# A fused transformer/SSM layer on eight cores: the RMS norm factor applied after the wide input projections instead of before them

## What was changed

The wide chunks get the high and low halves of the input times the norm weight, without the factor of the token: ScalarE writes hH from xloc with the weight as scale, VectorE forms hL in one operation, and B's first unit (first_unit) starts on each feature tile as it is ready. Squares go to ScalarE and GpSimd, whole tokens at once; their sum and the dt product run in four column groups of TensorE (step_sum, step_dtm), each on a quarter of the tokens, dt as one plain float32 product in place of three. The roots, four rows of tokens, are spread to all partitions by a product with ones (step_rsb). The factor is multiplied in where a chunk is copied from PSUM, which VectorE now does for all kinds. ownh is normed by GpSimd. The long VectorE chain for dt is cut in three and put behind chunks 3 to 5, the cumulative sums (dt2) stand one chunk later, the gathers oH and oL behind the second g chunk. The sums of squares for the grouped norm and the norm of the mixed rows are first added up by GpSimd, so TensorE does 1 and 2 products in place of 4 and 8.

```diff
-NORM = ((0, CH // 2), (CH // 2, CH), (CH, 2 * CH), (2 * CH, LT))
+PIECES = ((0, CH // 2), (CH // 2, CH), (CH, 2 * CH), (2 * CH, LT))
+PIECE_OF = {0: (0, 1), 1: (2,), 2: (3,)}
+QC = SEQ // 4
+Q4 = QC + DS
...
-ON_DVE = "zgqbaouvd"
-TAKEN = []
-_n = {"act": 0, "dve": 0}
-for _c in CHUNKS:
-    _e = "dve" if _c[0] in ON_DVE else "act"
-    _n[_e] += 1
-    TAKEN.append((_e, _n[_e]))
 TAKES = [[q] for q in range(NC)]
+TAKES[0], TAKES[1], TAKES[2] = [], [], [0, 1, 2]
...
-_at(chunk_of("B", 0), "dt1")
-_at(chunk_of("C", 1, False), "own")
-_at(chunk_of("C", 1) + 1, "dt2")
-_at(chunk_of("C", 1) + 1, "rload", 0)
-_at(chunk_of("C", 1) + 1, "rload", 1)
+_at(2, "rsb")
+_at(2, "dtm")
+_at(2, "ownh")
+_at(3, "dt1")
+for _i in range(3):
+    _at(3 + _i, "dt1v", _i)
+_at(chunk_of("g", 1), "own")
+_at(chunk_of("C", 1) + 2, "dt2")
+_at(chunk_of("C", 1) + 2, "rload", 0)
+_at(chunk_of("C", 1) + 2, "rload", 1)
...
-STEPS = [("sum", 0), ("sum", 1), ("sum", 2), ("dtc", 0), ("sum", 3)]
+STEPS = []
 for _q in range(NC):
-    if 1 <= _q < 3:
-        STEPS.append(("dtc", _q))
+    if _q == 2:
+        STEPS.append(("sum",))
...
-            sp.dma_start(ones, t["consts"][:, P:2 * P]).then_inc(ones_in, 16)
             sp.dma_start(par[:, :], t["par"]).then_inc(par_in, 16)
-            for c in range(len(NORM)):
-                sp.dma_start(xloc[:, :, normed(c)], t["x_loc"][:, :, normed(c)]).then_inc(x_in[c], 16)
-                if c == 1:
+            for c in range(len(PIECES)):
+                sp.dma_start(xloc[:, :, piece(c)], t["x_loc"][:, :, piece(c)]).then_inc(x_in[c], 16)
+                if c == 0:
+                    load_unit(0)
+                elif c == 2:
                     sp.dma_start(wdt[:, :], t["w_dt"]).then_inc(wdt_in, 16)
-                elif c == 2:
-                    load_unit(0)
+                    sp.dma_start(ones, t["consts"][:, P:2 * P]).then_inc(ones_in, 16)
+            load_unit(1)
             sp.dma_start(consts[:, 0:P], t["consts"][:, 0:P]).then_inc(const_in, 16)
             sp.dma_start(consts[:, 2 * P:], t["consts"][:, 2 * P:]).then_inc(const_in, 16)
-            for u in range(1, RAW):
-                if u == RAW - 1:
-                    sp.wait_ge(ss_mm, 2 * len(NORM))
+            for u in range(2, RAW):
...
+            for c in range(len(PIECES)):
+                pool.wait_ge(x_in[c], 16)
+                half = xloc[:, KD // 2:KD, piece(c)]
+                pool.tensor_tensor(sq[1][:, :, piece(c)], half, half, ALU.mult).then_inc(sq_pool, 1)
+            pool.wait_ge(wdt_in, 16)
+            pool.wait_ge(par_in, 16)
+            pool.tensor_tensor(wdtn[:, :].rearrange("p (k h) -> p k h", k=KD), wdt[:, :].rearrange("p (k h) -> p k h", k=KD),
+                               norms[:, 0:KD].unsqueeze(2).to_broadcast([P, KD, SH]), ALU.mult).then_inc(wdtn_done, 1)
+            for i in range(1, SPL - 1):
+                low_part(pool, SPLIT_UNITS[i])
+            pool.wait_ge(ss_mm, 1)
             pool.memset(craw[0][:, :], 0.0).then_inc(pads, 1)
             pool.memset(craw[1][:, :], 0.0).then_inc(pads, 1)
-            pool.wait_ge(wdt_in, 16)
-            pool.tensor_copy(wdtH[:, :], wdt[:, :]).then_inc(wdt_hi, 1)
-            pool.wait_ge(wdt_hi, 1)
-            pool.tensor_tensor(wdtL[:, :], wdt[:, :], wdtH[:, :].bitcast(F32), ALU.subtract).then_inc(wdt_split, 1)
-            low_hidden(0)
-            low_hidden(1)
-            low_part(pool, SPLIT_UNITS[0])
-            low_hidden(2)
-            low_hidden(3)
-            for i in range(1, SPL - 1):
-                low_part(pool, SPLIT_UNITS[i])
-            pool.wait_ge(xn_done, KD * len(NORM))
-            pool.tensor_copy(ownh[:, :, 0:P], xloc[:, :, OWN0:SEQ:RES])
-            pool.tensor_copy(ownh[:, :, P:NO], xloc[:, :, SEQ:LT]).then_inc(ownh_done, 1)
+            def step_ownh():
+                for n, (dst, src) in enumerate(((slice(0, P), slice(OWN0, SEQ, RES)), (slice(P, NO), slice(SEQ, LT)))):
+                    w = dst.stop - dst.start
+                    pool.tensor_tensor(ownh[:, :, dst], xloc[:, :, src], norms[:, 0:KD].unsqueeze(2).to_broadcast([P, KD, w]), ALU.mult).then_inc(own_w, 1)
+                    pool.wait_ge(own_w, n + 1)
+                    pool.wait_ge(rs_ev, 2)
+                    ins = pool.tensor_tensor(ownh[:, :, dst], ownh[:, :, dst], rs[:, src].unsqueeze(1).to_broadcast([P, KD, w]), ALU.mult)
+                ins.then_inc(ownh_done, 1)
...
+            def step_y(p):
+                g, m = divmod(p, XT)
+                if m:
+                    pool.wait_ge(ysq_done, p + 1)
+                    if m > 1:
+                        pool.wait_ge(ysq_sum, (XT - 1) * g + m - 1)
+                    pool.tensor_tensor(ysq[:, 0, :], ysq[:, 0, :], ysq[:, m, :], ALU.add).then_inc(ysq_sum, 1)
...
-            def step_sum(c):
-                if c == 0:
-                    pe.wait_ge(ones_in, 16)
-                for half in range(2):
-                    if half == 1 and c < 2:
-                        pe.wait_ge(sq_dve, c + 1)
-                    else:
-                        pe.wait_ge(sq_act, c + 1 if c < 2 else 2 * c - 1 + half)
-                    for k in range(KD // 2):
-                        mm = pe.matmul(X[c][:, 0:width(c)], ones, sq[half][:, k, 0:width(c)], start=half == 0 and k == 0,
-                                       stop=half == 1 and k == KD // 2 - 1)
-                    mm.then_inc(ss_mm, 1)
-            def step_dtc(c):
-                pe.wait_ge(wdt_split, 1)
-                dst, cols = X[c][0:SH, 0:CH], columns(c)
-                n = next(i for i, (_, hi) in enumerate(NORM) if hi == cols.stop)
-                order = [*range(KD // 2, KD), *range(KD // 2)]
-                for k in order:
-                    if k == KD // 2:
-                        pe.wait_ge(hL_pool, 2 * n + 1)
-                    elif k == H_POOL:
-                        pe.wait_ge(hL_dve, n + 1)
-                    elif k == 0:
-                        pe.wait_ge(hL_pool, 2 * n + 2)
-                    wh, wl = wdtH[:, k * SH:(k + 1) * SH], wdtL[:, k * SH:(k + 1) * SH]
-                    pe.matmul(dst, wh, hH[:, k, cols], start=k == order[0], stop=False)
-                    pe.matmul(dst, wh, hL[:, k, cols], start=False, stop=False)
-                    mm = pe.matmul(dst, wl, hH[:, k, cols], start=False, stop=k == order[-1])
+            def step_sum():
+                pe.wait_ge(ones_in, 16)
+                pe.wait_ge(sq_act, len(PIECES))
+                pe.wait_ge(sq_pool, len(PIECES))
+                for whole in range(2):
+                    for k in range(KD):
+                        for g in range(4):
+                            dst, cols = quarter(g, whole)
+                            mm = pe.matmul(X[0][32 * g:32 * g + 32, dst], ones[:, 0:32], sq[k // 4][:, k % 4, cols], start=k == 0, stop=k == KD - 1)
+                mm.then_inc(ss_mm, 1)
+            def step_rsb():
+                for i in range(2):
+                    pe.wait_ge(m4_done, i + 1)
+                    mm = pe.matmul(X[1 + i][:, :].rearrange("p (g n) -> p g n", g=2), ones, m4[:, 2 * i:2 * i + 2, 0:QC], start=True, stop=True)
+                    if i:
+                        mm = pe.matmul(X[3][:, 0:DS], ones, m4[:, 0, QC:Q4], start=True, stop=True)
+                    mm.then_inc(rb_mm, 1)
+            def step_dtm():
+                pe.wait_ge(wdtn_done, 1)
+                for whole in range(2):
+                    for k in range(KD):
+                        for g in range(4):
+                            dst, cols = quarter(g, whole)
+                            mm = pe.matmul(X[4][32 * g:32 * g + 32, dst], wdtn[:, k * SH:(k + 1) * SH], xloc[:, k, cols], start=k == 0, stop=k == KD - 1)
                 mm.then_inc(dt_mm, 1)
...
+            def first_unit(q):
+                pe.wait_ge(w_lo0, 1)
+                for c in PIECE_OF[q]:
+                    dst = U[q][:, PIECES[c][0] - q * CH:PIECES[c][1] - q * CH]
+                    for k in range(KD):
+                        pe.wait_ge(hL_done, KD * c + k + 1)
+                        wh, wl = wH[0][:, k * P:(k + 1) * P], wL[0][:, k * P:(k + 1) * P]
+                        pe.matmul(dst, wh, hH[:, k, piece(c)], start=k == 0, stop=False)
+                        pe.matmul(dst, wh, hL[:, k, piece(c)], start=False, stop=False)
+                        mm = pe.matmul(dst, wl, hH[:, k, piece(c)], start=False, stop=k == KD - 1)
+                mm.then_inc(mm_done, 1)
...
-                pe.wait_ge(ysq_done, XT * (g + 1))
+                pe.wait_ge(ysq_sum, (XT - 1) * (g + 1))
                 behind(gs_sqrt, "g")
-                sums(ysq, XT).then_inc(gs_mm, 1)
+                sums(ysq, 1).then_inc(gs_mm, 1)
...
-                def square(c, half):
+                def square(c):
                     act.wait_ge(x_in[c], 16)
-                    if c:
-                        act.wait_ge(ss_mm, 2 * c - 1 + half)
```

(157 more changed lines are left out.)

134 lines of the change are left out of this document (55 added, 79 removed).

## What the kernel has to compute

```python
def rmsnorm(x, w):
    xf = x.astype(jnp.float32)
    y = xf * lax.rsqrt(jnp.mean(xf * xf, axis=-1, keepdims=True) + RMS_EPS)
    return (y * w.astype(jnp.float32)).astype(x.dtype)

def layer(x, kv_past, conv_prev, ssm_prev, p):
    h = rmsnorm(x, p['pre_mix_norm'])            # D_MODEL = 1024
    u = h @ p['w_in']
    qkv, z, xbc, dt_raw, gate_raw = split_in(u)
    ...                                          # three attention groups on qkv, merged: a_out
    conv_in = jnp.concatenate([conv_prev.astype(x.dtype), xbc], axis=1)
    ...                                          # conv of width 4 + silu -> xs, bm, cm
    dt = jax.nn.softplus(dt_raw.astype(jnp.float32) + p['dt_bias'].astype(jnp.float32))
    ...                                          # y, s_new = ssd_chunked(xs, dt, a, bm, cm, s0)
    y = gated_group_rmsnorm(y.reshape(b, l, D_INNER).astype(x.dtype), z, p['ssd_norm'])
    mixed = (gate_a * (a_out @ p['w_attn_out']) + gate_b * (y @ p['w_ssd_out'])) @ p['w_out']
    x = x + rmsnorm(mixed, p['post_mix_norm'])
    h2 = rmsnorm(x, p['pre_ffn_norm'])
    gu = h2 @ p['w_up']
    f = (jax.nn.silu(gu[..., :D_FF]) * gu[..., D_FF:]) @ p['w_down']
    return x + rmsnorm(f, p['post_ffn_norm']), ...
```

## The kernel as it stood

| | |
|---|---|
| median of 3 runs | 829.55 us (828.62 to 843.56) |
| profiled execution | 827.83 us, span of its slowest core 825.6 us |
| TensorE busy, in the span | 784.6 us (95%) |
| VectorE / ScalarE / GpSimd busy | 370.3 (45%) / 322.8 (39%) / 147.8 us (18%) |
| stage of the convolution and scan, 100 to 430 us | TensorE 324.7 of 330 us, VectorE 217.4, ScalarE 179.5, GpSimd 48.2 |
| first products for dt (L749 to L751) | 72 matmuls, in three runs of 24 |
| chunk matmuls (L817 to L819 wide, L813 narrow) | the first wide one at 41.66 us |

### One profiled run, no edit

How to read it: one execution, slowest core, us unless ns; L and a number is a source line. 1 busy time by engine, 2 the same in 40 slices (tenths; PEclk the granted TensorE clock), 3 DMA queues, 4 the chain that set the end, 5 groups by cost and what they waited for, 6 DMA issues and landing times. The chain is left out here.

```text
span 825.6 us, 15198 instructions; the slowest of 8 cores (816.8 to 825.6 us)
## 1 busy us (share of the span) xinstructions
PE 784.6 (95%) x6323; PEld 754.7 (91%) x6323; DVE 370.3 (45%) x736; ACT 322.8 (39%) x626; POOL 147.8 (18%) x72
## 2 busy tenths in 40 slices
PE   2798999999999999999999999999999998999996
PEld 2488999999999999999999999999999997999996
DVE  1748487657666567665665100123341255111112
ACT  2547564555545474546545322454221312000100
POOL 1481121121211112121002243634100001000001
PEclk9898999999999999999999999999999998999998
DMA  7701323423432423221346322995678684888880
GB/s 201 242 30 52 117 77 128 127 79 135 146 129 55 150 64 91 79 77 52 86 108 173 109 77 67 303 292 192 182 238 261 215 286 147 271 281 291 281 254 28
DMA packets 46420, 127.45 MB, mean 154 GB/s; under 512 B 4736, under 2 KB 17824, under 8 KB 46240
## 3 DMA queue, kind: packets, MB, share of 16 engines
q1 hardware_dynamic: 45872, 125.32, 48.5%
q10 hardware_dynamic: 480, 1.16, 0.4%
HBM read 122.02 MB, written 11.16 MB: 161 GB/s over the span
## 5 line engine op out<-in xcount | busy, mean ns | idle before, releaser
L817 PE MATMUL ps<-hH,wH 128*128 128x344 f32 (+3 forms) x672 | 217.5, 324 | 0.0
L819 PE MATMUL ps<-hH,wL 128*128 128x344 f32 (+3 forms) x672 | 211.7, 315 | 0.0
L818 PE MATMUL ps<-hL,wH 128*128 128x344 f32 (+3 forms) x672 | 211.5, 315 | 0.0
L514 POOL TENSOR_TENSOR wL<-wraw,wH 128x1024 fp32r<-128x1024 f32 x48 | 117.7, 2452 | 410.0 <-ACT wH L508 410.0
L1411 DVE SCALAR_TENSOR_TENSOR cacc<-craw,par,cacc 128x1035 f32<-128x1035 f32 (+1 forms) x72 | 106.8, 1484 | 53.4 <-ACT cacc L1188 51.7
L817 PEld LDWEIGHTS ps<-hH,wH 128*128 128x128 f32 x672 | 126.9, 189 | 2.6
L818 PEld LDWEIGHTS ps<-hL,wH 128*128 128x128 f32 x672 | 126.9, 189 | 0.1
L819 PEld LDWEIGHTS ps<-hH,wL 128*128 128x128 f32 x672 | 126.8, 189 | 0.0
L813 PE MATMUL ps<-mixs,wraw 128*128 128x136 f32 x832 | 101.6, 284 | 3.6 <-DVE mixs L1670 3.5
L813 PEld LDWEIGHTS ps<-mixs,wraw 128*128 128x128 f32 x832 | 100.1, 194 | 4.4 <-issue 3.2
L813 PE MATMUL ps<-ownh,wraw 128*128 128x136 f32 x704 | 89.1, 281 | 0.0
(11 more groups left out here) (268 smaller groups left out, 1048.3 us busy)
## 6 DMA issues: line engine op xcount, KB each, us to landing
wraw<-w_stream_dram SPq DMA_DIRECT2D x186, 512.0 KB, 4.5
dr<-cum_scr SPq DMA_DIRECT2D x16, 328.0 KB, 3.6
xloc<-x_loc_dram SPq DMA_DIRECT2D x2, 1376.0 KB, 19.5
vraw<-cache_dram SPq DMA_DIRECT2D x9, 256.0 KB, 10.2
kt<-keys_dram SPq DMA_DIRECT2D x4, 512.0 KB, 6.8
kvs_out<-cache_dram SPq DMA_DIRECT2D x2, 992.0 KB, 7.8
xloc<-x_loc_dram SPq DMA_DIRECT2D x2, 688.0 KB, 12.2
sT<-state_ssm_dram SPq DMA_DIRECT2D x16, 64.0 KB, 3.4
```

The costliest lines, as they stand in the source:

```text
L514: eng.tensor_tensor(wL[u % RAW][:, :], wraw[u % RAW][:, :], wH[i % SPL][:, :].bitcast(F32), ALU.subtract).then_inc(w_lo, 1)
L817: pe.matmul(bank(q), wh, sH[:, k, lo:hi], start=k == 0, stop=False)
L818: pe.matmul(bank(q), wh, sL[:, k, lo:hi], start=False, stop=False)
L819: mm = pe.matmul(bank(q), wl, sH[:, k, lo:hi], start=False, stop=end)
```

## A guess before measuring

The prediction took TensorE, busy 95% of the span, to bound the kernel, with time won at the start. Gains of 18, 4 and 2 us against 5 us for copies: 829.5 - 24 + 5, about 810.5 us, range 799 to 821.

## Measured

Slower: a run takes 2.1% more time than it did.

The changed kernel took 843.07 us (median of 4 runs, 841.36 to 851.03) beside 829.09 us for the kernel before: ratio 1.0207, 95% interval 1.0161 to 1.0253. Some executions of any kernel are slower with the cores of one die at a lower clock, and the ratio compares only the others, so it is not that of the two medians. The changed kernel is slower; whether by more than 2% the interval leaves open. The profiled execution took 842.97 us, its slowest core a span of 841.1 us.

What follows compares the result with a forecast made beforehand.

Steps and rivals of the forecast that it cites:

- The start: Ahead of the C products: C should start near 44 us, not 62, a gain of 18 us.
- the 36 assumed: VectorE's 32 operations for hL at the start need about 18 us plus waits for data, ending near 36 us.
- the 4 us assumed: Sums of squares at the start: about 4 us if four column groups of TensorE overlap; the same for dt.
- Root, reciprocal and spreading: Behind the end of hL at the start, ahead of C: about 3 us.
- The wait for the decays: Behind the first C products: the 2.6 us wait and the half clock behind it should mostly go, minus 4 us.
- The copies: VectorE takes over 68 copies of 0.44 us and 32 for keys; banks may come free late, plus 5 us.
- The sums of the later norms: Later norms: 18 sums saved on TensorE, minus 2 us.
- The other side of the forecast: VectorE copies stall TensorE 1.5 us or more in each of 16 pairs, about 832 us; over 2% slower had chance 0.03.

## Looking back

### Why the prediction was wrong

The forecast was 810.5 us, 2.3% faster; measured were 843.07 us, 2.1% slower. The main cause of the slowdown: VectorE, which now multiplies and copies every wide chunk out of PSUM in the order of its one queue, has 27 us more to do in the scan stage (256.0 us beside 229.2 with the copies on ScalarE) and releases TensorE late. The forecast's 5 us for this was too small, because it weighed only whether banks come free. With the wide copies put back on ScalarE as plain copies, the factor left out, the kernel took 1.0036 times the kernel before in place of 1.0207. Two further losses came from the new order of VectorE's work, 1.1% for the chain of dt and 1.0% for the gathers. Against the forecast the largest gap lies earlier: at the first z chunk it had 22 us gained, and 0.4 were. Point by point:

**The start, said to gain 18 us by bringing the C products from 62 to 44 us: right in kind, half in size.** They began at 53.1. VectorE ended hL at 33.8 us, earlier than the 36 assumed. The sums took the 4 us assumed, but ran to 37.2 us, and the working (36, then 3 and 4) has no place for them behind hL, nor for the last B chunk, which waits behind them: 4.1 us. Root, reciprocal and spreading were put at 3 us and held TensorE for 5.9 (41.2 to 47.1); dt was put at 4 us and took 6.05, its first part at half clock. Both stand behind a collision of VectorE and GpSimd, told below. On core 3 of the same execution, where m was made without it, the last B chunk ended at 39.9, dt began at 41.87 and took 4.2 us at full clock, and C began at 46.0.

**The wait for the decays, said to go and give 4 us: wrong, it grew from 2.6 to 10.5 us.** With the half clock behind it this used up the gain of the start: at the first z chunk the 9.3 us gained were 0.4. The chain was taken as coming earlier by itself because dt comes earlier. VectorE's timeline of the changed kernel shows that it does not:

```profile
53.24 0.43 DVE L1346 TENSOR_TENSOR dt<-ps,r 128x264 f32<-128x264 f32 x1 [2.25 <-PE ps L764]
55.41 5.97 DVE L1413 SCALAR_TENSOR_TENSOR cacc<-craw,par,cacc 128x1035 f32<-128x1035 f32 x3 [1.73 <-ACT cacc L1179]
...
62.13 0.42 DVE L1373 COPY dv<-ps 128x256 f32<-128x256 f32 x1
...
73.71 2.36 DVE L1413 SCALAR_TENSOR_TENSOR cacc<-craw,par,cacc 128x523 f32<-128x523 f32 x3
...
77.46 0.31 DVE L1399 TENSOR_SCALAR du<-du 128x288 f32<-128x288 f32 x1
```

dt is scaled at 53.7 us, but the chain's first read of it is at 62.1, where before it was at 62.6, behind three taps of the first B row that before stood behind the chain; the taps of C and copies lie inside it. TensorE had no chunk left ahead of the decays from 67.3 us on. With the chain in one piece and those taps behind it, the products with the decays began at 66.7 us in place of 77.8 and the kernel took 1.0092 times the kernel before. The diff showed the new order plainly; it was read as a way to free banks and not as a delay.

**The copies, put at 5 us: they cost 14.** The forecast weighed banks: TensorE has two chunks of slack, so a late copy should seldom stop it. It did not; no wait names the copy of a chunk. It stops for tiles of the scan further back in VectorE's queue. The same place in the scan, VectorE before and after, then TensorE before and after:

```profile
139.77 0.50 DVE L1440 TENSOR_SCALAR dr<-dr 128x656 f32<-128x656 f32 x1
140.19 0.35 DVE L1490 SCALAR_TENSOR_TENSOR ypre<-xo,par,ps 128x136 f32<-128x136 f32 x1
```

```profile
141.34 0.50 DVE L1444 TENSOR_SCALAR dr<-dr 128x656 f32<-128x656 f32 x1
141.76 0.51 DVE L1662 TENSOR_TENSOR craw<-ps,rs 128x344 f32<-128x344 f32 x1
142.18 0.34 DVE L1494 SCALAR_TENSOR_TENSOR ypre<-xo,par,ps 128x136 f32<-128x136 f32 x1
```

```profile
140.68 1.06 PE L824 MATMUL ps<-consts,cacc 128*128 128x128 f32 x8 [0.49 <-DVE ypre L1490]
```

```profile
142.68 1.37 PE L853 MATMUL ps<-consts,cacc 128*128 128x128 f32 x8 [1.95 <-DVE ypre L1494]
```

A copy of 0.51 us stands right ahead of ypre, and TensorE, whose next transposes need the bank that ypre reads, waits 1.95 us and not 0.49; its 8 transposes then take 1.37 us where 8 at full clock take 1.06. The copy in front explains only 0.4 of the 1.5 us more. The rest was lost further back: dr, just ahead, begins 1.6 us later than before (140.20 beside 138.63 us), though TensorE's transposes of the row in front were only 0.5 us later (122.50 beside 122.01). ScalarE, relieved of the copies, waits for them instead: it stood idle 85.6 us in all before the first term of the convolution, for VectorE's last copy of a row. A share of two thirds of busy time looked like room, but VectorE's idle time there lies between works that TensorE waits for in turn.

**The gathers oH and oL: not in the forecast at all, 1.0%.** Placed behind the second g chunk they stand between TensorE's transposes of the last row and VectorE's xte and xdt. VectorE's timeline of the changed kernel:

```profile
453.16 1.09 DVE L1351 CAST oHL<-hL 128x1024 fp32r<-128x1024 f32 x1
...
456.22 0.20 DVE L1354 CAST oHL<-hL 128x64 fp32r<-128x64 f32 x1 [0.95 <-ACT oHL L1125]
...
456.97 1.47 DVE L1463 TENSOR_TENSOR xte<-ps,te 128x512 f32<-128x512 f32 x3
```

TensorE waited 3.5 us, ran on at half clock, and the stretch took 18.5 us and not 12.4. With the gathers moved ahead of the cumulative sums it took 11.7 us, and the kernel 1.0109 times the kernel before.

**The sums of the later norms, put at 2 us: right in kind, rather low.** The 18 products saved are 36 rows of about 0.12 us in the trace, two for each, so an estimate is 4.2 us. With them back on TensorE the kernel took 1.0262 times the kernel before, 4.6 us over the changed one, with overlapping intervals.

**The other side of the forecast** was named as copies that stall TensorE by 1.5 us in each of the 16 pairs, over 24 us in all, with 832 us; the chance of 0.03 was for more than 2% slower. The kind of mechanism was the one that came, though through tiles of the scan and not through banks; at 14 us, under 1 us a pair, it was milder than named, and the two losses of order came on top.

With the chain in one piece, the gathers moved and the copies on ScalarE the kernel took 0.9909 times the kernel before: that much is left of the gain of the start, without the factor that the copies would have to carry. With the two moves alone, and a whole output, it was 1.0020 (1.0000 to 1.0039): no gain is shown. Whether the factor can be had cheaper, and the gathers' ScalarE half placed so that te is not held up (TensorE waited 8.8 us for it), was not tried.

### What to carry to other kernels

Before moving work to an engine that "has room", find in its timeline what stands right behind the new work in its queue and who waits for that; 97 copies of about half a microsecond in front of such tiles cost 14 us here, though VectorE was busy only two thirds of the stage and no bank came late. When a stage starts earlier, follow the whole chain that its end waits for: the 9.3 us gained at the first products met a chain on VectorE that had been put later, and then te on ScalarE, which itself waited for VectorE. And when work is moved out of one busy place, check which wait it lands in front of.

### What the runs showed of the hardware

**A wait costs TensorE more than itself.** The slowest core was at half clock, 1.2 of 2.4 GHz, for 32 us in all before the change and 51 after, counted from where each trace first lists the clock (18 and 31 us), and each further stretch began in or behind a wait. Of the start of the changed kernel the list shows nothing, but there too TensorE was slow: until 30.4 us its products of 344 columns follow each other by 0.29 us, and from then on by 0.16. Behind the 10.5 us for the decays the 24 small product rows of dt2 took 5.2 us (79.9 to 85.1), and 5.0 in the kernel before, behind 2.6 us of waiting; with the chain in one piece, where they did not wait, they took 2.76 us:

```profile
67.81 2.76 PE L787 MATMUL ps<-du,consts 128*128 128x32 f32 x24
```

Even a wait of 1.95 us in a stage 95% busy was followed by a drop, behind 142 and 241 us, though not behind 339: from one group of four pairs to the next it was 98.4 and 98.3 us with a drop and 96.8 without, beside 94.6 before.

**VectorE stood still while GpSimd read SBUF.** A copy of 3 elements a partition, 0.16 us elsewhere, took 2.09 us and ended with GpSimd's operation (GpSimd, then VectorE):

```profile
41.46 2.81 POOL L677 TENSOR_TENSOR ownh<-xloc,par 128x1024 f32<-128x1024 f32 x1
48.02 2.88 POOL L680 TENSOR_TENSOR ownh<-ownh,rs 128x1024 f32<-128x1024 f32 x1 [3.75 <-ACT rs L1115]
```

```profile
39.59 5.25 DVE L1341 TENSOR_TENSOR m<-r,par 128x528 f32<-128x528 f32 x2
...
48.83 2.09 DVE L1664 COPY craw<-par 128x3 f32<-128x3 f32 x1
```

48.83 + 2.09 and 48.02 + 2.88 are both 50.9. The two operations that make m, on the path to the C products, took 5.25 us together beside GpSimd's wL and ownh. On core 3 of the same execution they took 1.33:

```profile
38.51 1.33 DVE L1341 TENSOR_TENSOR m<-r,par 128x528 f32<-128x528 f32 x2
```

There the first ran beside a MEMSET of GpSimd, which reads nothing, and the second had begun 0.16 us ahead of GpSimd's wL (39.14 and 39.30 us). The Trainium skill, "SBUF — State Buffer", section "SBUF: two separate sides", says that the two engines share a port pair under an exclusive lock: of a GpSimd operation and a VectorE one in a two-port mode, or with two SBUF inputs if the GpSimd operation reads SBUF, the first to start has it for the whole instruction. The trace agrees. On cores 3, 5 and 6, where neither operation was held up, C began at 46.0 to 48.6 us; on cores 1, 2, 4 and 7, where both were, at 50.6 to 53.1. The spans were 836.0 to 837.4 and 836.1 to 841.1 us; no run took the collision away, so its cost to the kernel is not shown.

**Column groups overlap.** A plain float32 product is two rows of the trace. The sums' 32 products of 256 columns, in four column groups, are 64 rows, which took 3.7 us (33.5 to 37.2):

```profile
L745 PE MATMUL ps<-sq,consts 128*32 128x256 f32 x64 | 3.7, 379 | 0.0
```

In the kernel before 16 rows of 344 columns over the full width took 4.79 us; from them an estimate for 64 rows of 256 columns one behind the other is 14.3 us. The Trainium skill, "TensorEngine Tiling (Array Packing)", section "Key Properties", says that different tiles can load weights and multiply in parallel; the trace agrees, at 3.9 times with four groups. The 64 rows of 8 columns in front of them added 0.5 us (33.0 to 33.5).
